# A long convolution's buffer with a block's 32 channels adjacent in place of a channel's 130 blocks

## The edit

The last two dimensions of `aT` are exchanged, from channel, block to block, channel. All that touches it follows. Transposes now write and read 512 adjacent elements of a tile, where they stepped 130 elements (260 bytes). A matmul's 128 columns, which were adjacent, are now 32 elements (64 bytes) apart, and ScalarE writes its 4 channels of 128 blocks with the same step. Counts, arithmetic, waits and the buffer's size are the same.

```diff
-        aT = sb("aT", [128, 4, PH, ROW], BF16)
+        aT = sb("aT", [128, 4, ROW, PH], BF16)
...
-                            nc.tensor.matmul(out, lhsT=wbd[b % NWB][:, m, :], rhs=aT[:, j, c, 2:2 + NBLK], start=True, stop=False)
-                            mm = nc.tensor.matmul(out, lhsT=wbd[b % NWB][:, m + 1, :], rhs=aT[:, j, c, 1:1 + NBLK],
+                            nc.tensor.matmul(out, lhsT=wbd[b % NWB][:, m, :], rhs=aT[:, j, 2:2 + NBLK, c], start=True, stop=False)
+                            mm = nc.tensor.matmul(out, lhsT=wbd[b % NWB][:, m + 1, :], rhs=aT[:, j, 1:1 + NBLK, c],
                                                   start=False, stop=True)
...
-                    nc.scalar.activation(out=aT[:, b // 4, c0:c0 + 4, 2:2 + NBLK],
+                    nc.scalar.activation(out=aT[:, b // 4, 2:2 + NBLK, c0:c0 + 4].rearrange("p b c -> p c b"),
                                          in_=ps[:, n % 6, :].rearrange("p (c b) -> p c b", c=4),
...
-                    nc.vector.transpose(out=aT[:, u, :, 2 + 16 * i:18 + 16 * i].rearrange("p c b -> p b c"),
+                    nc.vector.transpose(out=aT[:, u, 2 + 16 * i:18 + 16 * i, :],
                                         in_=blocks(abuf[u % 2][:])).then_inc(s_at, 1)
...
                 nc.vector.transpose(out=blocks(ac[:, j, :]),
-                                    in_=aT[:, j, :, 2 + 16 * i:18 + 16 * i].rearrange("p c b -> p b c")).then_inc(s_bt, 1)
+                                    in_=aT[:, j, 2 + 16 * i:18 + 16 * i, :]).then_inc(s_bt, 1)
...
-            nc.vector.memset(aT[:, :, :, 0:2], 0.0)
+            nc.vector.memset(aT[:, :, 0:2, :], 0.0)
```

## The program it belongs to

```python
for l in range(2):
    h = rmsnorm(x, mix_norm_g[l])
    u = h @ w_in[l] + b_in[l]              # 1024 -> 512 + 512 + 3 * 512
    a = a_val * sigmoid(a_gate)            # 512 channels
    a = causal_dwconv(a, conv_a_w[l])      # 31 taps, per channel: the long conv
    a = silu(layernorm(a + conv_a_b[l]))
    s = g_b * causal_dwconv(g_c * v_sc)    # 3 taps: the short conv
    x = x + concat(a, s) @ w_out[l]
    h = rmsnorm(x, ffn_norm_g[l])          # then up-projection, 3-tap conv,
    x = x + ffn(h)                         # silu(gate) * val, down-projection
return rmsnorm(x, final_norm_g)
```

## Baseline

| | |
|---|---|
| timed runs | 3321.88 to 3616.6 us, median 3509.0 of 3 |
| profiled execution | 3318.3 us, span 3317.3 us on the slowest core |
| cores' spans | 3291.2 to 3317.3 us, granted clock 0.953 to 0.955 |
| TensorE busy | 2878.6 us, 87% |
| VectorE busy | 1885.1 us, 57% |
| ScalarE busy | 1367.8 us, 41% |
| chain that ended last | PE 64%, DVE 11%, issue 9%, ACT 7% |

### One profiled run, no edit

The page is one execution under the profiler, slowest core; times in us unless marked ns, Lnnn a source line. Parts: engine busy times, 40 slices in busy tenths (PEclk is TensorE's granted clock), DMA queues, the critical chain, the costliest instruction groups (busy, mean ns, idle before and its releaser), DMA issues.

```text
span 3317.3 us, 43574 instructions; the slowest of 8 cores (3291.2 to 3317.3 us)
## 1 busy us (share of the span) xinstructions
PE 2878.6 (87%) x12934; PEld 1277.3 (39%) x13188; DVE 1885.1 (57%) x2712; ACT 1367.8 (41%) x2711; POOL 704.2 (21%) x912
## 2 busy tenths in 40 slices
PE   4888864899999899899999997789898989889898
PEld 1333331344444344344444443334343434334343
DVE  2545553656474756547375644675665748375664
ACT  2333342535352544435253431553443536353542
POOL 0000001323121322312132210131322314141321
PEclk8999987999999999999999999899999999999999
DMA  6544717656674756644353545144544535354543
GB/s 147 90 82 83 132 52 122 173 162 185 186 204 143 213 170 182 181 156 164 134 184 138 176 153 170 53 136 141 178 171 137 184 121 193 118 178 133 186 155 124
DMA packets 122275, 496.66 MB, mean 150 GB/s; under 512 B 11728, under 2 KB 11856, under 8 KB 120272
## 3 DMA queue, kind: packets, MB, share of 16 engines
q1 hardware_dynamic: 102704, 378.77, 34.5%
q0 software_dynamic: 19344, 115.09, 16.3%
HBM read 514.51 MB, written 77.99 MB: 179 GB/s over the span
## 4 chain that ended last, share of the span: by engine, by line
PE 64%; DVE 11%; issue 9%; ACT 7%; DMA 4%; POOL 3%; another core or an unknown queue 1%; DVEq 0%; ACTq 0%; POOLq 0%; SPq 0%
PE ps L642 24%; PE ps L552 15%; PE ps L665 14%; PE ps L621 7%; DVE big L1043 4%; DVE h L953 3%; DMA big<-sU 2%; PE ps L510 2%; DMA xb<-xT 1%; POOL big L418 1%; POOL tmp L411 1%; ACT L753 1%; ACT big L813 1%; ACT L818 1%
## 5 line engine op out<-in xcount | busy, mean ns | idle before, releaser
L642 PE MATMUL ps<-h,big 128*128 128x512 bf16 x5519 | 1255.0, 382 | 98.2 <-DMA big<-sU 48.2
L1043 DVE SCALAR_TENSOR_TENSOR big<-ps,prm_sb,big 128x511 f32<-128x511 f32 (+1 forms) x1408 | 963.6, 741 | 317.9 <-ACT big L813 316.3
L642 PEld LDWEIGHTS ps<-h,big 128*128 128x128 bf16 x5632 | 550.0, 98 | 786.3 <-issue 146.5
L552 PE MATMUL ps<-h,big 128*128 128x512 bf16 x2511 | 598.4, 388 | 89.4 <-DVE h L953 34.0
L665 PE MATMUL ps<-big 128*128 128x512 bf16 x2759 | 624.1, 380 | 9.4 <-DMA big<-sD 4.9
L449 POOL TENSOR_TENSOR big<-big,fx 128x4 f32<-128x4 f32 x352 | 111.0, 315 | 1953.7 <-DVE big L1043 1953.6
L749 ACT ACTIVATE sq<-xb 128x512 bf16<-128x512 f32 x320 | 196.4, 627 | 702.6 <-DVE xb L1029 493.5
L813 ACT ACTIVATE big<-ps,prm_sb 128x512 f32<-128x512 f32 x704 | 477.0, 684 | 0.4
L418 POOL TENSOR_TENSOR big<-big 128x512 bf16<-128x512 f32 x352 | 462.8, 1315 | 0.8 <-issue 0.8
L552 PEld LDWEIGHTS ps<-h,big 128*128 128x128 bf16 x2560 | 250.0, 99 | 423.3 <-issue 150.4
L665 PEld LDWEIGHTS ps<-big 128*128 128x128 bf16 x2816 | 275.0, 98 | 339.3 <-issue 10.7
(11 more groups left out here) (76 smaller groups left out, 1376.0 us busy)
## 6 DMA issues: line engine op xcount, KB each, us to landing
big<-sU SPq DMA_DIRECT2D x352, 512.0 KB, 3.8
big<-sD SPq DMA_DIRECT2D x128, 704.0 KB, 4.2
big<-sA SPq DMA_DIRECT2D x80, 512.0 KB, 5.0
big<-sO SPq DMA_DIRECT2D x64, 512.0 KB, 3.6
sU<-wU POOLq DMA_DIRECT2D x22, 1024.0 KB, 17.2
xb<-xT SPq DMA_DIRECT2D x10, 2048.0 KB, 28.8
xM<-xb POOLq DMA_DIRECT2D x8, 2048.0 KB, 14.7
xb<-xM POOLq DMA_DIRECT2D x8, 2048.0 KB, 11.5
```

Of the source, the lines that this page charges most:

```text
L552: mm = nc.tensor.matmul(ps[:, 4 + s, :], lhsT=W[:, c, s * 128:(s + 1) * 128], rhs=hb[:, c, :], start=c == 0, stop=c == NCH - 1)
L642: mm = nc.tensor.matmul(ps[:, j % 2 * 2 + s, :], lhsT=W[:, c, s * 128:(s + 1) * 128], rhs=h[1][:, c, :], start=c == 0, stop=c == NCH - 1)
L1043: nc.vector.scalar_tensor_tensor(out=a[:, s, 2 - k:T], in0=ps[:, b + s, 0:T - 2 + k], scalar=pcol(l * PL + P_CFW + 6 * j + 3 * s + k), in1 ...
```

## A guess before measuring

The prediction took the tensor engine's strided matmuls to set the two long convolutions, with ScalarE just behind, and faster transposes to gain little: 3317 - 5 + 28 gives about 3340 us, range 3305 to 3410.

## Timing with the edit

Run time went up by 3.6%.

The changed kernel took 3442.02 us in the median (3432.26 to 3480.89), beside 3415.44 (3319.32 to 3616.6) for the one before. The ratio is 1.0356, 95% interval [1.0309, 1.0403]: about 118 us slower. (The median of before is raised by executions in which a die ran at a lower clock; the ratio compares undisturbed ones.) The slowest core's span went from 3317.3 to 3431.2 us.

A forecast was written before the change was run, and what follows sets the result against it.

The forecast's parts named there:

- 5 us of gain: Input projections: faster transposes remove some 135 us of VectorE work, little of it on the path; whole gain put at 5 us.
- 28 us of loss: Two long convolutions: strided columns costing the tensor engine twice as much add 14 us a layer, 28 us in both.
- the evictions: Long convolutions, 32 evictions each: ScalarE's writes step 64 bytes and were taken to stay just behind the matmuls.
- dear case: Evictions pay as the transpose's writes do, 1.7 us more each: 64 times 1.5 us over their slack make 3410 us.
- slack: Long convolutions: an eviction starts every 0.86 us; ScalarE is busy 0.60 and waits 0.26 for the matmuls.
- The matmuls' term: Long convolutions: a strided column costs twice what it did, so eight matmuls take some 0.43 us more, 28 us in all.
- The transposes: Input projections: 64 transposes fall from 2430 to about 710 ns, the 64 back from 1094 to about 700 ns.

## Afterwards

### Why the prediction was wrong

The forecast was 3340 us, 5 us of gain against 28 us of loss in the two long convolutions; it came out some 118 us slower than before (ratio 1.0356).

**The main cause, and the term that was priced too low: the evictions.** The forecast let ScalarE's strided eviction stay just behind the matmuls at no cost of its own, and only its dear case, 3410 us, let an eviction pay as the VectorE transpose's strided writes did. Each eviction of 128x512 rose from 606 to 2706 ns. In a long convolution 32 of them ran back to back, 2.23 us apart, and the loop, taken from its first weight load to ScalarE's first square behind it, grew from about 20 to 72.9 us, twice: 105 us. With only the evictions strided and the matmuls reading adjacent columns the loop stayed at 72.1 us and the kernel at 1.0304 times the time before; with neither strided the ratio was 0.9976. What an eviction pays for is the order of its writes: the same elements written to the same places, four adjacent channels at a time, took 597 ns. A warning lay in the trace of before: the VectorE transpose that wrote with a 260-byte step took 2430 ns, and the one that only read with it 1094. A far step on the writing side was the dear one, and the change moved it from VectorE, where it was idle time, to ScalarE, where it set the loop. 2430 / 512 is 4.7 ns an element for VectorE's writes, 2.23 us / 512 is 4.4 for ScalarE's.

The Trainium skill says under SBUF — State Buffer, Specifications (TRN2), that the memory has 16-byte lines and wants at least two accesses to a line for full bandwidth. The 597 ns with four neighbours and 2706 ns with none agree with it in kind; how much a lone access costs was measured here, and no run varies the step of one engine's writes.

**The slack that was not there.** The forecast read ScalarE as waiting 0.26 us for each eviction. That holds for the first evictions of a loop, while the granted clock was 0.50 after the tensor engine had waited 8.7 us. The other 27 came every 0.57 us, with the clock at 1.0 for most of them. What held them to that was VectorE, which places the weights: its copies ran without a gap, 1.21 us for a batch of 8 channels, which is two evictions, while ScalarE was busy 3.50 of 4 us. The forecast did not name this limit. So the dear case had the size of an eviction right and its slack wrong: it took 1.7 us more each, 1.5 over the slack, 96 us in all; measured were 2.23 less 0.57, 1.66 us, and 64 times that is 106 us.

**The matmuls' term: too small, and hidden.** The forecast let a strided column cost twice what it did and so counted 0.43 us for eight matmuls, 28 us in all. That is a base of 0.054 us a matmul, the pace of the full clock (0.057 us measured on adjacent columns), though it was added to a loop of 0.86 us an eviction, eight matmuls at the lower clock's 0.107. A strided one takes 0.217 us, or 1.70 ns a column, at either clock, 3.8 times the adjacent one at the full clock: with 44 matmuls of unused result ahead of it the loop began at a clock of 1.0, and the pace was still 0.217. With evictions cheap and matmuls strided the loop was 56.4 us and the ratio 1.0184, about 60 us. In the changed kernel this second cost stands behind the first: mending either alone leaves more than half of the loss, and the two do not add.

**What held.** The transposes fell to 711 and 698 ns, as forecast, 135 us of VectorE work in all, and next to nothing of it reached the end: the first long convolution began at 439.8 us in the mean of the cores before and after, and the product ahead of each transpose only idled longer (208.1 us in place of 147.5). With the transposes' layout alone changed the ratio was 0.9976 [0.9949, 1.0004], which is not told from the forecast's 5 us nor from zero.

**The stretch between the loops.** It was 9.6 us longer in the mean of the cores after (1610.1 against 1600.5). It varies more from core to core (1588.3 to 1609.8 before, 1594.4 to 1618.6 after), and it was 1611.2 us in the mean of four cores with the transposes alone changed, whose ratio was below 1. The profiled execution of before was a short one: its mean span over the cores was 3305.9 us, against 3310.1 to 3323.2 in nine later executions of the same kernel, 3316.9 in the mean. Three of the changed kernel had 3418.9 to 3424.8, 3421.9 in the mean: 105 us more, which is what the two loops grew by. So this stretch is likely no part of the loss, as far as executions at different times can be set side by side. The 118 us rest on two executions of before, 3321.88 and 3319.32 us; against the nine later ones (3337.9 us) the changed kernel's three (3438.8 us) are 101 us slower.

### What to carry to other kernels

A layout has a reader and a writer on each engine, and making one side adjacent makes another side step: price each with its own row, writes apart from reads, and ask on which engine the time is idle. Where a step can't be avoided, let the innermost loop write a few neighbours before it steps; that cost nothing more here. Read slack from the whole of a loop and not from its first lines, which can lie at the lower clock, and look for the engine that has no gap: here it was VectorE with its copies of weights, which the first lines do not show.

### What had not been expected of the hardware

- With filler matmuls ahead of the loop the tensor engine's granted clock was 1.00 from 442 to 446 us and 0.50 from 450 us on under strided matmuls, though the records show it busy without a break (4.00 of 4 us), and it stayed there for the rest of the loop. Before, with adjacent columns, it rose from 0.50 to 1.00 in the same loop.
- A matmul of 128 columns 64 bytes apart takes 0.217 us at both clock levels, 2.0 times an adjacent one at the lower level (0.107 us) and 3.8 times at the full one (0.057 us).
- ScalarE read PSUM in steps of 512 bytes at no cost: 597 ns, as with runs of 128 elements.
